# Buffers, banks and the order of panel preparation in a fused three-layer transformer kernel

**Profile.** The page is one execution under the profiler, slowest core; times in us unless marked ns, Lnnn a source line. Parts: engine busy times, 40 slices in busy tenths (PEclk is TensorE's granted clock), DMA queues, the critical chain, the costliest instruction groups (busy, mean ns, idle before and its releaser), DMA issues.

```text
span 1073.9 us, 15598 instructions
## 1 busy us (share of the span) xinstructions
PE 1054.0 (98%) x5944; PEld 911.6 (85%) x5944; DVE 774.9 (72%) x1229; ACT 654.0 (61%) x1176; POOL 35.4 (3%) x38
## 2 busy tenths in 40 slices
PE   7999999999999999999999999999999999999997
PEld 5987888888799878888887888888899988888886
DVE  5888988778767889878887755665676857566554
ACT  6767765567657778566667645545566657454454
POOL 0830000000000000000000000000000000000000
PEclk9999999999999999999999999999999999999999
DMA  9854866565563347565554765556345515655641
GB/s 349 324 181 134 245 204 208 185 202 182 180 213 109 109 148 251 189 200 193 185 189 137 237 195 195 177 196 216 128 161 162 198 60 192 200 177 195 191 144 40
DMA packets 56778, 198.14 MB, mean 185 GB/s; under 512 B 6576, under 2 KB 8536, under 8 KB 56704
## 3 DMA queue, kind: packets, MB, share of 16 engines
q1 hardware_dynamic: 56448, 196.94, 56.1%
q0 software_dynamic: 112, 0.20, 0.1%
q10 hardware_dynamic: 144, 0.00, 0.0%
HBM read 195.35 MB, written 1.25 MB: 183 GB/s over the span
## 4 chain that ended last, share of the span: by engine, by line
PE 93%; DVE 4%; ACT 2%; issue 1%; DMA 0%; SPq 0%; ACTq 0%
PE G L1407 27%; PE Y L1465 25%; PE G L1411 14%; PE G L1392 3%; PE G L1394 3%; PE G L1393 3%; PE G L1442 2%; PE G L1443 2%; PE G L1448 2%; PE Y L1460 1%; DVE w_low L855 1%; PE Y L1393 1%; PE Y L1392 1%; PE Y L1394 1%; PE G L1590 1%; PE Y L1473 1%
## 5 line engine op out<-in xcount | busy, mean ns | idle before, releaser
L855 DVE TENSOR_TENSOR w_low<-raw,w_high 128x1024 fp32r<-128x1024 f32 x352 | 423.8, 1222 | 37.6 <-ACT w_high L442 36.0
L442 ACT CAST w_high<-raw 128x1024 fp32r<-128x1024 f32 x352 | 363.5, 1046 | 4.9 <-DMA raw<-in_panels 4.4
L1407 PE MATMUL G<-x_parts,w_high 128*128 128x512 f32 x1280 | 319.6, 392 | 0.0
L1407 PEld LDWEIGHTS G<-x_parts,w_high 128*128 128x128 f32 x1280 | 234.1, 188 | 44.7
L529 ACT COPY big<-G 128x512 f32<-128x512 f32 x80 | 46.9, 587 | 240.3 <-PE G L1411 240.3
L1411 PEld LDWEIGHTS G<-x_parts,w_low 128*128 128x128 f32 x1280 | 174.6, 190 | 12.5
L1411 PE MATMUL G<-x_parts,w_low 128*128 128x256 f32 x1280 | 178.5, 282 | 0.0
L959 DVE TENSOR_TENSOR w<-G,big 128x512 f32<-128x512 f32 x80 | 55.3, 691 | 166.5 <-ACT big L529 166.5
L1465 PE MATMUL Y<-w_high,a_high 128*128 128x512 f32 x420 | 132.0, 395 | 1.1 <-DVE a_low L968 1.1
L1465 PE MATMUL Y<-w_high,a_low 128*128 128x512 f32 x420 | 130.0, 390 | 0.0
L1465 PE MATMUL Y<-w_low,a_high 128*128 128x512 f32 x420 | 129.7, 390 | 0.0
(11 more groups left out here) (246 smaller groups left out, 1183.7 us busy)
## 6 DMA issues: line engine op xcount, KB each, us to landing
raw<-in_panels SPq DMA_DIRECT2D x352, 512.0 KB, 4.3
gain_pre<-in_gains SPq DMA_DIRECT2D x7, 512.0 KB, 6.2
gain_post<-in_gains SPq DMA_DIRECT2D x4, 512.0 KB, 6.8
big<-in_xT SPq DMA_DIRECT2D x4, 256.0 KB, 7.4
h<-in_x SPq DMA_DIRECT2D x2, 512.0 KB, 11.2
big<-rel_rows SPq DMA_DIRECT2D x8, 128.0 KB, 5.2
out_y<-w SPq DMA_DIRECT2D x4, 256.0 KB, 2.2
big<-in_w_s SPq DMA_DIRECT2D x1, 512.0 KB, 13.4
```

The lines of the kernel that those rows point to most:

```text
L442: s.copy(WH[:, n % RING, :], raw[:, n % RAWS, :]).then_inc(hi, 1)
L855: v.tensor_tensor(WL[:, n % RING, :], raw[:, n % RAWS, :], WH[:, n % RING, :].bitcast(F32), ALU.subtract).then_inc(lo, 1)
L1407: mm(out, WH[:, n % RING, k * P:(k + 1) * P], X2[:, k, :, :], start=k == 0, stop=False, skip_group_check=True)
```

**Starting point.**

- median of three runs: 1075.36 us (1074.56 to 1075.71)
- the profiled execution's own time: 1075.71 us
- its span: 1073.9 us
- PE / PEld busy: 1054.0 us (98%) / 911.6 us
- DVE busy: 774.9 us (72%)
- ACT busy: 654.0 us (61%)
- POOL busy: 35.4 us (3%)
- granted TensorE clock, mean: 0.998
- DMA, mean over the span: 185 GB/s
- panel load, issue to landing: 4.3 us (median of 352)
- `w_high` cast L442: 1046 ns mean, 352 of them
- `w_low` subtraction L855: 1222 ns mean, 352 of them
- chain that ended last: PE 93%, DVE 4%, ACT 2%, issue 1%

**Computes.**

```python
def gmlp_mixer(x, w_in, ln_g, ln_b, w_s, b_s, w_out):
    z = jax.nn.gelu(x @ w_in)
    u, v = z[..., :GMLP_WIDTH], z[..., GMLP_WIDTH:]
    v = layernorm(v, ln_g, ln_b)
    ...
    v = jnp.einsum('gpq,bnqgc->bnpgc', ws, v) + b_s.T[None, None, :, :, None]
    return (u * v.reshape(B, S, GMLP_WIDTH)) @ w_out

def conv_ffn(x, w_up, conv_w, conv_b, w_down):
    h = causal_dwconv(x @ w_up, conv_w, conv_b)
    g, u = h[..., :D_FF], h[..., D_FF:]
    return (jax.nn.gelu(g) * u) @ w_down

def first_block(x, norm_g, ...):
    h = x
    for layer in range(DEPTH):            # DEPTH = 2: gmlp_mixer, then diff_attention
        y = rmsnorm(h, norm_g[layer, 0])
        ...
        h = h + rmsnorm(y, norm_g[layer, 1])
        y = rmsnorm(h, norm_g[layer, 2])
        y = conv_ffn(y, ffn_w_up[layer], ffn_conv_w[layer], ffn_conv_b[layer], ffn_w_down[layer])
        h = h + rmsnorm(y, norm_g[layer, 3])
    return h

def second_block(x, positions, ...):
    for l in range(DEPTH_2):              # DEPTH_2 = 1
        x = x + FFN_RES * swiglu(rms_norm(x, ffn1_norm[l]), ffn1_w_gate[l], ffn1_w_up[l], ffn1_w_down[l])
        u = rms_norm(x, mix_norm[l]) @ w_in[l]
        ...
        x = x + jnp.concatenate([a_out, b_out], axis=-1) @ w_out[l]
        x = x + FFN_RES * swiglu(rms_norm(x, ffn2_norm[l]), ffn2_w_gate[l], ffn2_w_up[l], ffn2_w_down[l])
    return rms_norm(x, final_norm)
```

**Change tried.** It does several things at once. `raw` has five buffers instead of seven. `cr`, `diag`, `lamrow`, `posi` and `posb` get tiles of their own instead of parts of others. The two row sums of the gMLP weights and the spread factors of token norms go to other PSUM banks, with other waits of TensorE around them. The relative-bias rows are fetched from the sixth panel of the first FFN on, instead of the eighteenth. The rotary part of `kT` is copied by GpSimd instead of a DMA. And several `upto` and `share` calls prepare panels at another point: around boundary 3, in the first two and last two blocks of the FFNs, at the conv FFN's end on VectorE and ScalarE, and after the first MoBA scores.

```diff
--- before.py
+++ after.py
@@ -29,7 +29,7 @@
 FF = 2816
 NF = FF // P
 W = 1024
-RAWS = 7
+RAWS = 5
 RING = 8
 EPS = 1e-6
 NEG = -1.0e30
@@ -120,11 +120,11 @@
         dist = sb("dist", [P, SC])
         cosk, sink, facq = (sb(n, [P, T]) for n in ("cosk", "sink", "facq"))
         krt, rot = sb("krt", [P, T]), sb("rot", [P, T])
-        rkvs = sb("rkv", [P, T])
+        CRs, rkvs = sb("cr", [P, T]), sb("rkv", [P, T])
         par = sb("par", [P, N_PAR])
         cst = sb("cst", [P, N_CST])
         ones = sb("ones", [P, P])
-        diag = big2[:, 0:TT * P].rearrange("p (t q) -> p t q", t=TT)
+        diag = sb("diag", [P, TT, P])
         rtc = sb("rtc", [P, 4])
         stdc = sb("stdc", [P, 4])
         eps = sb("eps", [P, 1])
@@ -144,8 +144,9 @@
         ssr = sb("ssr", [P, TT, HEADS])
         lams = sb("lams", [P, 4])
         subg = sb("subg", [P, 1])
-        lamrow = rkvs[:].rearrange("p (a b) -> p a b", a=4)
-        posi = dist[:, 0:T + TT].bitcast(I32)
+        lamrow = sb("lamrow", [P, 4, DIFF_D])
+        posi = sb("posi", [P, T + TT], I32)
+        posb = sb("posb", [P, 2, T + TT], I32)
 
         Y = ps("Y", [P, 4, 512])
         G = ps("G", [P, 4, 512])
@@ -155,7 +156,6 @@
         wa, wb, wc = (w3[:, i, :].rearrange("p (a b c) -> p a b c", a=2, b=2) for i in range(3))
         xn = w3[:, 1:3, :].rearrange("p a b -> p (a b)")[:, 0:TT * D].rearrange("p (t d) -> p t d", t=TT)
         posf = w3[:, 0, 0:3 * (T + TT)].rearrange("p (a b) -> p a b", a=3)
-        posb = w3[:, 0, 3 * (T + TT):5 * (T + TT)].rearrange("p (a b) -> p a b", a=2).bitcast(I32)
         vg = big1[:].rearrange("p (t c) -> p t c", t=TT)
         sg = big1[:].rearrange("p (k t) -> p k t", k=KT)
         u8 = big2[:].rearrange("p (k t) -> p k t", k=KT)
@@ -174,7 +174,7 @@
         kT = big3[:, 0:2048].rearrange("p (e t) -> p e t", e=HEADS)
         craw = w3[:, 0, 0:5 * T].rearrange("p (k t) -> p k t", k=5)
         csq = w3[:, 1, 0:5 * T].rearrange("p (k t) -> p k t", k=5)
-        CR, rkv = facq[:], rkvs[:]
+        CR, rkv = CRs[:], rkvs[:]
         csum = big2[:, 0:2 * T].rearrange("p (a t) -> p a t", a=2)
         cdiags = big2[:, 2 * T:4 * T].rearrange("p (i c) -> p i c", i=4)
         relw = otk[:].rearrange("p a b c -> p (a b c)")[0:32, 0:HEADS + REL]
@@ -357,14 +357,10 @@
                 if n == FFN0 + 2:
                     sp.wait_ge(vp_r, 2)
                     sp.wait_ge(rel_wr, 16)
-                    sp.dma_start(lamrow.rearrange("p a b -> p (a b)"),
+                    sp.dma_start(lamrow[:].rearrange("p a b -> p (a b)"),
                                  io["lam"].to_broadcast([P, 4 * DIFF_D])).then_inc(lam_in, 16)
-                if FFN0 + 18 <= n < FFN0 + 50 and (n - FFN0 - 18) % 4 == 0:
-                    table_rows((n - FFN0 - 18) // 4)
-                if n == MIX + 24:
-                    sp.wait_ge(kr_r, 1)
-                    sp.dma_start(kT[ROT:P, :, :], krt[ROT:P, :].unsqueeze(1).to_broadcast([P - ROT, HEADS, T]))\
-                        .then_inc(kt_rot, 16)
+                if n >= FFN0 + 6 and (n - FFN0 - 6) % 4 == 0 and n < FFN0 + 6 + 32:
+                    table_rows((n - FFN0 - 6) // 4)
                 load(n)
             for t in range(TT):
                 for c in range(2):
@@ -426,6 +422,9 @@
             link(g.memset(bias[0:64, :, SC - 64:SC], NEG))
             g.tensor_copy(bias[:, :, 0:P], bias[:, :, SC - P:SC]).then_inc(bias_r, 1)
 
+            pool.wait_ge(kr_r, 1)
+            g.tensor_copy(kT[ROT:P, :, :], krt[ROT:P, :].unsqueeze(1).to_broadcast([P - ROT, HEADS, T]))\
+                .then_inc(kt_rot, 1)
 
 
         @block.scalar
@@ -482,7 +481,7 @@
                 if b in POST:
                     y_square(b, 0, 0), y_square(b, 0, 1)
                     y_root(b, 0)
-                    upto(base + (3 if b == 1 else 2))
+                    upto(base + (3 if b in (1, 3) else 2))
                     h_rms(b, 0)
                     upto(base + 3)
                     x_high(b, 0, 0), x_high(b, 0, 1)
@@ -520,7 +519,7 @@
 
             def share(f, base, left):
 
-                seen = base + (FFN_AT["u", f] if f >= 2 else 2 + f)
+                seen = base + (FFN_AT["u", f] if f >= 2 else 4)
                 todo = min(seen + RING, PANELS - 1) + 1 - made[0]
                 upto(made[0] - 1 + -(-todo // left))
 
@@ -539,8 +538,8 @@
                     conv_ffn(ph, base)
                 else:
                     swiglu_ffn(ph, base)
+                preload(ACT.Sqrt)
                 upto(base + 3 * NF + 1)
-                preload(ACT.Sqrt)
 
             def conv_ffn(ph, base):
 
@@ -567,9 +566,7 @@
                         lows_out(ph, base, f)
                     if f:
                         gelu(f - 1)
-                    if f == NF - 1:
-                        upto(base + 3 * NF - 1)
-                    elif f >= 2:
+                    if f < NF - 1:
                         share(f, base, 3)
                     last_tap(f)
                     if f < NF - 1:
@@ -763,6 +760,7 @@
             for e in range(6, HEADS):
                 high_head(e)
                 upto(DIFF + 26 + e)
+            upto(DIFF + 34)
 
             boundary(3, ACT.Gelu_apprx_tanh)
             ffn(1, FFN1, True)
@@ -948,8 +946,8 @@
                 return ap.unsqueeze(1).to_broadcast([ap.shape[0], n, ap.shape[1]])
 
             def share(f, base, left):
-                seen = base + (FFN_AT["u", f] if f >= 2 else 2 + f)
-                todo = min(seen + RING - 1, PANELS - 1) + 1 - made[0]
+                seen = base + (FFN_AT["u", f] if f >= 2 else 4)
+                todo = min(seen + RING - (f < NF - 2), PANELS - 1) + 1 - made[0]
                 upto(made[0] - 1 + -(-todo // left))
 
             def summed(ph, f):
@@ -1001,15 +999,14 @@
                     if f:
                         dve.wait_ge(taps, ph * NF + f)
                         gated_up(f - 1)
-                    if f == NF - 1:
-                        upto(base + 3 * NF - 1)
-                    elif f >= 2:
+                    if f < NF - 1:
                         share(f, base, 3)
                     first_taps(f)
                     if f:
                         hidden_low(ph, f - 1)
                     if f < NF - 1:
                         share(f, base, 1)
+                upto(base + 3 * NF)
                 dve.wait_ge(taps, ph * NF + NF)
                 gated_up(NF - 1)
                 hidden_low(ph, NF - 1)
@@ -1092,10 +1089,10 @@
             upto(7)
             upto(8)
             dve.wait_ge(pos_in, 32)
-            v.tensor_scalar(posb[:, 0, :], posi, 12, None, ALU.arith_shift_right)
-            link(v.tensor_scalar(posb[:, 1, :], posi, 4095, None, ALU.bitwise_and))
-            v.tensor_copy(posf[:, 0, :], posi)
-            v.tensor_copy(posf[:, 1:3, :], posb).then_inc(pos_r, 1)
+            v.tensor_scalar(posb[:, 0, :], posi[:], 12, None, ALU.arith_shift_right)
+            link(v.tensor_scalar(posb[:, 1, :], posi[:], 4095, None, ALU.bitwise_and))
+            v.tensor_copy(posf[:, 0, :], posi[:])
+            v.tensor_copy(posf[:, 1:3, :], posb[:]).then_inc(pos_r, 1)
             upto(10)
             for t in range(TT):
                 if t == 1:
@@ -1105,7 +1102,7 @@
                     last = v.bn_stats(lnst[:, t, c, :], vg[:, t, half(c)])
                 if t == 0:
                     dve.wait_ge(r0_ps, 1)
-                    v.tensor_copy(rkvs[:], Y[:, 1, 0:T]).then_inc(r0_r, 1)
+                    v.tensor_copy(rkvs[:], Y[:, 2, 0:T]).then_inc(r0_r, 1)
             link(last)
             for t in range(TT):
                 last = v.bn_aggr(lnmv[:, t, :], lnst[:, t, :, :])
@@ -1113,7 +1110,7 @@
             dve.wait_ge(rowsum_r, 1)
             dve.wait_ge(par_in, 16)
             for k in range(KT):
-                r = Y[:, 2 + k // 4, (k % 4) * P:(k % 4 + 1) * P]
+                r = Y[:, k // 4, (k % 4) * P:(k % 4 + 1) * P]
                 last = v.scalar_tensor_tensor(out=off[:, k, :], in0=r, scalar=par[:, C_LNB + k:C_LNB + k + 1],
                                               in1=bsrow[:, k * P:(k + 1) * P], op0=ALU.mult, op1=ALU.add)
             last.then_inc(off_r, 1)
@@ -1124,7 +1121,7 @@
                 last = v.tensor_scalar(vg[:, t, :], vg[:, t, :], lnmv[:, t, 0:1], lnr[:, t:t + 1],
                                        ALU.subtract, ALU.mult)
             last.then_inc(vhat_r, 1)
-            U_BANK = (0, 1, 2, 3)
+            U_BANK = (2, 0, 1, 3)
 
             def scale_u(k):
                 dve.wait_ge(used, KT + 2 * k + 2)
@@ -1255,7 +1252,7 @@
             low_head(6)
             upto(DIFF + 31)
             low_head(7)
-            upto(DIFF + 33)
+            upto(DIFF + 34)
 
             boundary(3)
             ffn(1, FFN1, True)
@@ -1296,11 +1293,11 @@
             v.tensor_tensor(rot[ROT:P, :], Y[ROT:P, 3, 0:T], sink[ROT:P, :], ALU.mult)
             link(v.tensor_tensor(krt[ROT:P, :], krt[ROT:P, :], cosk[ROT:P, :], ALU.mult))
```

(16 more changed lines are left out.)

**Forecast.** It took TensorE, busy 1054.0 of 1073.9 us, as the bound. Terms of 1.0 (gMLP), 2.3 (conv FFN ends), 0.2 (boundary 3) and 0.1 (attention) gave +3.6 us, 1079.0; it predicted 1078.8 us, range 1075.2 to 1081.8.

**Outcome.** The kernel now needs 1.4% more time.

| | before | after |
|---|---|---|
| median of the timed runs | 1075.53 us (1074.56 to 1075.88, 4 runs) | 1089.99 us (1087.27 to 1092.41, 4 runs) |
| ratio | | 1.0135, 95% interval 1.0109 to 1.0162 |
| span of the profiled execution | 1073.9 us | 1087.2 us |
| PE busy | 1054.0 us | 1057.9 us |
| ScalarE's waits for panels | 4.4 us, 4 times | 14.4 us, 18 times |

The changed kernel is 14.5 us slower, 1.3%. The forecast was 1078.8 us with a range up to 1081.8. TensorE's waits in the changed kernel: engine, line, releaser, then us in total, times, longest.

What follows compares the result with a forecast made beforehand.

Steps and rivals of the forecast that it cites:

- five raw buffers still give a panel five slots of about 2.8 us for its 4.3 us load: Panel loading, whole kernel: fewer buffers hardly reach TensorE, which waits for a panel's low part only 3.0 us in all.
- its sum: Whole kernel: gMLP 1.0, conv FFN ends 2.3, boundary 3 0.2 and attention 0.1 give +3.6 us, 1079.0 us.
- the list of places without slack: Whole kernel: only places where TensorE has no slack count; gMLP, conv FFN ends, boundary 3 and attention get terms.
- The ends of the conv FFNs: End of both conv FFNs: earlier subtraction and later casts delay the boundary's norm, about +1.0 us each; +2.3 with moved subtractions.
- the moved subtraction: End of both conv FFNs: the subtraction moved out of the last block costs +0.15 us each.
- gMLP: gMLP: first u tile waits for the copy ending at 34.97, the third for offsets ending at 41.33; about +1.0 us.
- The boundary after attention 1: Boundary 3: the 1.36 us fourth-panel wait goes, but one more 1.2 us subtraction delays the norm; about +0.2 us.
- The second attention: Attention: the factors wait for a panel, mostly behind another wait; +0.1 us.
- the copy on GpSimd hardly reaches TensorE: Whole kernel: TensorE is the bound, so an earlier bias or GpSimd copy hardly reaches it; no term given.

**Why the prediction was wrong.**

**The main cause: panels asked for before they can have landed, ahead of the work that TensorE waits for.** The change takes two of seven raw buffers away and, in the first two blocks of each conv FFN, prepares panels 9 to 12 (counted from 0), two of them ahead of block 0's last tap. With five buffers the load of panel 9 can only start when panel 4's low part is done, and that of panel 10 after panel 5's; in the changed kernel the latter took 5.33 us, and ScalarE, which works in program order, stood 1.75 and 0.57 us at the two casts with the taps behind them. TensorE then waited 2.74 us in the first conv FFN and 1.71 in the second. Five buffers alone took 1075.90 us against 1075.12, the early preparation alone 1075.84, both together 1080.39 (+5.3 us, ratio 1.0047, 1.0030 to 1.0064), and with the bias rows' earlier fetch 1082.77 (+7.7 us, 1.0053 to 1.0083): over half of the 14.5 us.

**The failed step: "five raw buffers still give a panel five slots of about 2.8 us for its 4.3 us load".** That is the mean rate of an FFN. At its start VectorE catches up on five panels in 5.99 us, one per 1.2 us, so five slots are 6 us and not 14, and ScalarE's cast runs ahead of VectorE: in the first conv FFN panel 9's load started at 97.73 us, ScalarE was free for it at 101.14, 3.4 us later, and could cast it only at 102.89. The prediction listed the moved preparation nowhere in its sum, and judged each edit by itself; the two are harmless one by one.

**TensorE's waits of before were taken as the list of places without slack.** In the first conv FFN the sum for block 2 ended at 108.57 + 0.69 = 109.26 us and TensorE used it at 109.36. A wait that is 0.1 us from happening is not in the view of waits, and this one became 2.74 us. The two rows of the kernel before:

```profile
108.57 0.69 DVE L959 TENSOR_TENSOR w<-G,big 128x512 f32<-128x512 f32 x1
109.36 2.07 PE L1407 MATMUL G<-x_parts,w_high 128*128 128x512 f32 x8
```

**The clock's share.** After the 2.74 us wait the granted clock fell to 0.50 of full from 114.6 to 117.6 us (0.74 over the window from 115 to 120), which cost another 1.6 us. No term of the sum allowed for that. The Trainium skill, "TensorE: Matmul & The Clock Gate", section "What's actually happening", says that the array's clock has two levels, 1.2 and 2.4 GHz, set by how busy the engine has been; the trace agrees, with 0.50, the lower level, from 114.6 to 117.6 us, and 0.92 and 0.74 as means of windows that hold some of both.

**The ends of the conv FFNs: right mechanism, too small.** The prediction said that a subtraction ahead of the last product, and the table load ahead of a panel's cast, delay the boundary by 1.0 us at each, and a subtraction moved out of the last block by 0.15 us: +2.3 us. These edits alone took 1079.12 us against 1075.23, +3.9. The mis-sized term is the moved subtraction: it had filled VectorE's wait for ScalarE's taps in the last block. In its new place the block's sum comes later and VectorE then idles 0.70 us for the taps, so TensorE's wait for the hidden low part grew from 0.54 to 1.28 us, +0.74 and not +0.15. The boundary's own delay was sized about right: it shows as a wait of 0.6 us before the turn of the first normed half, and TensorE falls 0.8 to 1.0 us further behind there.

**gMLP: right mechanism, somewhat small.** The forecast was +1.0 us for the copy and the offsets that TensorE now meets earlier; the trace has both waits, 0.70 and 0.33 us. TensorE began the row sums 0.2 us ahead of before (32.52 against 32.75) and reaches the group products 1.3 us late, so the stretch cost 1.6 us.

**The boundary after attention 1: about right.** The forecast was that a subtraction moved ahead of the norm takes back what the wait for the fourth panel gives. That wait of 1.36 us is gone, and one of 1.07 us for the norm has come instead; the stage lost 0.5 us, forecast 0.2.

**The second attention: wrong.** The forecast was +0.1 us, for the factors that now stand behind one more subtraction; the trace lost 1.5. One subtraction took 2.47 us instead of 1.23 while GpSimd copied the rotary keys from 811.93 to 814.87 us, and it ended 1.1 us after the copy did, about its own length. With the same order and no GpSimd copy it took 1.23 us and the kernel 1075.46 against 1075.23. The prediction had said that the copy on GpSimd hardly reaches TensorE, and gave it no term. The copy was not run by itself, so its part rests on these two traces. The Trainium skill, "SBUF — State Buffer", section "Who interferes with whom", says that a VectorE instruction with two SBUF inputs and a GpSimd instruction that reads SBUF exclude each other; the subtraction reads `raw` and `w_high`, both in SBUF, and the trace agrees: 2.47 us beside the copy, 1.23 without.

**The sum with measured terms.** First blocks and bias rows 7.7, conv ends 3.9, gMLP 1.6, boundary 0.5, second attention 1.5: 15.2 us, where 14.5 were measured. The first two are timed differences, the last three are read from single profiles.

**What to carry to other kernels.**

Fewer prefetch buffers and an earlier place for the consumer are one question: check the two together, at the burst rate after a stage boundary, by asking when the buffer of the item is freed, when its load lands, and what stands behind its first use on an in-order engine. Before calling an edit free, read how early the product of each moved step was done before TensorE used it; the view of waits shows only slack that is already negative. A copy put on GpSimd is not off the path just because its own reader comes late: look at what VectorE runs beside it.

**What the runs showed of the hardware.**

- A TensorE wait of 2.74 us was followed by windows with a granted clock of 0.92 and 0.74, one of 1.71 us by none. The length of the wait did not decide it: with five buffers and the early preparation alone a wait of 1.94 us was followed by a fall and one of 2.06 was not, and with the bias rows' earlier fetch as well, one of 2.00 was and one of 2.53 was not. The five executions of the changed kernel spread with the clock, from a span of 1085.5 us at a mean clock of 1.000 to 1090.6 us at 0.993, while 37 executions of the kernel before stayed within 1.8 us. A stall can cost more than its length, and not the same in each run.
- A 128 x 1024 subtraction of VectorE took 2.47 us beside a 2.94 us GpSimd copy of 64 x 2048, against 1.23 us alone; the one that had started 0.03 us ahead of the copy, at 811.90 us, kept its 1.23.
